# Finding the 256 best positions of eight sample rows: one bit a round on 8 partitions, or four bits a round on 128

**Profiler page.** How to read it: one execution, slowest core, us unless ns; L and a number is a source line. 1 busy time by engine, 2 the same in 40 slices (tenths; PEclk the granted TensorE clock), 3 DMA queues, 4 the chain that set the end, 5 groups by cost and what they waited for, 6 DMA issues and landing times. The chain is left out here.

```text
span 4921.9 us, 47118 instructions
## 1 busy us (share of the span) xinstructions
PE 3652.9 (74%) x15047; PEld 2147.6 (44%) x15048; DVE 1789.0 (36%) x3970; ACT 885.8 (18%) x1625; POOL 593.3 (12%) x813
## 2 busy tenths in 40 slices
PE   5997566754577999499969999154788657499995
PEld 2343333442233444244448887143566423244442
DVE  2000688854332111320046664424554321411113
ACT  1000322221010000110023332013444310100001
POOL 0000422232000000100021111022211110000001
PEclk8999555666788999799979988575788868799997
DMA  6662210002117964312120000141000031476463
GB/s 232 235 206 95 69 42 21 16 29 79 41 49 291 323 235 145 109 66 80 52 76 16 31 31 1 42 108 31 18 15 5 36 108 41 163 278 217 169 217 139
DMA packets 219220, 511.53 MB, mean 104 GB/s; under 512 B 30545, under 2 KB 87722, under 8 KB 212109
## 3 DMA queue, kind: packets, MB, share of 16 engines
q1 hardware_dynamic: 194752, 431.15, 25.5%
q0 software_dynamic: 16768, 52.57, 3.2%
q10 hardware_dynamic: 7504, 25.35, 1.3%
HBM read 440.26 MB, written 80.87 MB: 106 GB/s over the span
## 5 line engine op out<-in xcount | busy, mean ns | idle before, releaser
L785 PE MATMUL z_ps<-w_cols,featT 128*128 128x438 f32 (+1 forms) x1664 | 635.8, 539 | 3.6 <-PEq L114 3.6
L785 PEld LDWEIGHTS z_ps<-w_cols,featT 128*128 128x128 f32 x1664 | 313.3, 191 | 330.3 <-issue 330.3
L2356 PE MATMUL g_ps<-wg,xT 128*128 x736 | 327.5, 598 | 1.7 <-ACT xT L2385 0.8
L2373 PE MATMUL y_ps<-wd,hT 128*128 x736 | 326.8, 597 | 1.3
L2356 PE MATMUL u_ps<-wu,xT 128*128 x736 | 323.4, 592 | 0.0
L812 DVE COPY z_cols<-z_ps 128x438 f32<-128x438 f32 (+1 forms) x52 | 32.1, 617 | 658.0 <-PE z_ps L785 546.8
L2413 DVE TENSOR_TENSOR hid<-sg,u_ps 128x512 f32<-128x512 f32 x46 | 31.6, 686 | 608.1 <-PE u_ps L2356 608.1
L1025 ACT ACTIVATE lg<-lg,nmax 128x128 f32<-128x128 f32 (+7 forms) x192 | 143.7, 748 | 521.0 <-DVE nmax L1010 520.7
L993 PE MATMUL t_ps<-ident,lg 128*128 128x128 f32 x816 | 154.9, 324 | 106.8 <-ACT probT L1032 66.7
L877 PE MATMUL mix_ps<-w_out_cols,featT 128*128 128x512 f32 x512 | 222.6, 595 | 0.0
L2356 PEld LDWEIGHTS g_ps<-wg,xT 128*128 128x128 f32 x736 | 141.2, 192 | 180.0 <-issue 180.0
(11 more groups left out here) (737 smaller groups left out, 5640.9 us busy)
## 6 DMA issues: line engine op xcount, KB each, us to landing
wg<-in_w_expert_gate SPq DMA_DIRECT2D x32, 2048.0 KB, 8.3
wu<-in_w_expert_up SPq DMA_DIRECT2D x32, 2048.0 KB
wd<-in_w_expert_down SPq DMA_DIRECT2D x32, 2048.0 KB
w_ada_later<-in_w_ada SPq DMA_DIRECT2D x40, 1024.0 KB, 5.4
y_slots<-y_rows ACTq DMA_DIRECT2D x46, 512.0 KB, 8.0
cx<-z_even SPq DMA_DIRECT2D x24, 512.0 KB, 4.7
w_cols<-in_o_w_in SPq DMA_DIRECT2D x12, 886.0 KB, 7.0
z_odd<-z_cols SPq DMA_DIRECT2D x48, 221.5 KB
```

What stands on the lines that cost most here:

```text
L785: last = pe.matmul(acc[q % 4][:, 0:n], featT[:, k, m * P:(m + 1) * P], w[i % 2][:, k, 0:n], start=(k == 0), stop=(k == KC - 1))
L2356: last = pe.matmul(ps[:, :], xT[:, j, :], wt[:, ring, j, :].rearrange("p one f -> p (one f)"), start=(j == 0), stop=(j == KC - 1))
L2373: last = pe.matmul(y_ps[:, cols], hT[:, f, :], X.down[:, ring, f, cols] .rearrange("p one f -> p (one f)"), start=(f == 0), stop=(f == FC ...
```

**Old kernel.**

| what | value |
|---|---|
| median of 3 runs | 4928.44 us (4923.95 to 4934.82) |
| the profiled execution: its own time, its span | 4923.68 us, 4921.9 us |
| busy over the span: TensorE, VectorE, ScalarE, GpSimd | 74%, 36%, 18%, 12% |
| granted TensorE clock, mean of the span | 0.819 |
| 1197.2 to 1251.0 us (the search): VectorE busy | 50.50 us of 53.80 |
| the same stretch: TensorE, ScalarE, GpSimd busy; granted clock; DMA share | 0, 0, 0 us; 0.50; 0.00 |
| 1264 to 1290 us (the attention behind it): granted clock | 0.57 |
| 1320 to 1420 us (the output projection and on): TensorE busy; granted clock | 100.00 us of 100.00; 1.00 |

**Task.**

```python
rel = jax.nn.relu(jnp.einsum('bthd,bsd->bths', qi, kidx))
score = jnp.einsum('bths,bth->bts', rel, wi) * (IDX_HEADS * IDX_DIM) ** -0.5
_, idx = lax.top_k(score, n_keep)          # n_keep = min(256, 1025 // 4) = 256
k_sel, v_sel = gather_kv(idx)
...
logits = einsum('bthgd,btnhd->bthgn', qg, k_sel) * HEAD_DIM ** -0.5 + bias
p = masked_softmax(logits, ...)
```

**Modification.** Each sample row's scores are copied by TensorE to 16 partitions (8 rows x 16 copies = 128). In a round the 16 copies of a row try 16 thresholds that differ in the next four bits; VectorE counts for all of them in one pass, compares each count with the number needed, and TensorE sums over a row's 16 copies how many thresholds were low enough. That sum, less one, is the value of the four bits. Eight rounds replace 31 (seven of four bits, one of three). The score rows are read from PSUM, where TensorE left them; the constant tables are made by GpSimd in the first block, and the head weights s_wi are loaded in the mask block.

```diff
+class FourBits:
+    COPIES = P // NB
+    SHIFTS = (27, 23, 19, 15, 11, 7, 3, 0)
+    ROUNDS = len(SHIFTS)
...
+    def tables(self, pool):
...
+        pool.memset(self.same[:, :, :], 1.0).then_inc(filled, 1)
+        pool.memset(self.first[:, :, :], 0.0).then_inc(filled, 1)
+        pool.iota(self.place[:, :], pattern=[[0, 1]], base=0, channel_multiplier=1).then_inc(filled, 1)
+        pool.memset(self.copy[:, :, :], 0.0).then_inc(filled, 1)
+        pool.wait_ge(filled, 4)
+        step(pool.affine_select(out=self.copy[:, :, :], ...), cut)
+        step(pool.affine_select(out=self.same[:, :, :], ...), cut)
+        step(pool.affine_select(out=self.same[:, :, :], ...), cut)
+        step(pool.affine_select(out=self.first[:, :, :], ...), cut)
+
+    def begin(self, dve, step, sem, base):
+        self.base = base
+        for r, shift in enumerate(self.SHIFTS):
+            low = self.COPIES - 1 if shift else 7
+            step(dve.tensor_scalar(self.own[:, r:r + 1], self.place[:, :], low, shift, ALU.bitwise_and,
+                                   ALU.logical_shift_left), sem)
+        step(dve.memset(self.base[:, :], 0), sem)
+        step(dve.tensor_tensor(self.guess[:, :], self.base[:, :], self.own[:, 0:1].bitcast(U32), ALU.bitwise_or), sem)
+
+    def advance(self, dve, step, sem, r, places):
+        shift = self.SHIFTS[r]
+        each = 1.0 if shift else 0.5
+        step(dve.tensor_scalar(self.step[:, :], places[:, :], each, -1.0, ALU.mult, ALU.add), sem)
+        step(dve.scalar_tensor_tensor(self.base[:, :], self.step[:, :], shift, self.base[:, :], ALU.logical_shift_left,
+                                      ALU.bitwise_or), sem)
+        if r + 1 < self.ROUNDS:
+            step(dve.tensor_tensor(self.guess[:, :], self.base[:, :], self.own[:, r + 1:r + 2].bitcast(U32), ALU.bitwise_or), sem)
...
-            score = tile_of(nc, c2, "s_score", [NB, PAST + 1])
-            top = TopByBits(nc, c2, NB, PAST + 1, "s_top")
+            score = tile_of(nc, c2, "s_score", [P, W])
+            top = TopByBits(nc, c2, P, W, "s_top", rank=rank)
...
+                    sp.dma_start(wi[:, :], z[Z_S:Z_S + NB, E_WI:E_BG]).then_inc(wi_loaded, 16)
...
-                    top.begin(dve, step, picked, score[:, :], PAST + 1)
-                    for b in top.BITS:
-                        top.round(dve, step, picked, b, PAST + 1)
-                    top.finish(dve, step, picked, score[:, :], PAST + 1)
+                    dve.wait_ge(copies_made, 1)
+                    copies = s_ps[:, :, :].rearrange("p a n -> p (a n)")[:, 0:W]
+                    top.begin(dve, step, picked, copies, W)
+                    F.begin(dve, step, picked, top.guess[1])
+                    for r in range(F.ROUNDS):
+                        step(dve.tensor_scalar(top.flag[:, :], top.sign[:, :], F.guess[:, :].bitcast(F32), 0.0, ALU.is_ge,
+                                               ALU.add, accum_out=top.count[:, :]), picked)
+                        step(dve.tensor_scalar(F.enough[:, :], top.count[:, :], top.need[:, :], None, ALU.is_ge), enough_made)
+                        dve.wait_ge(places_summed, r + 1)
+                        F.advance(dve, step, picked, r, n_ps[r % 2])
+                    top.finish(dve, step, picked, copies, W)
...
+                    pe.wait_ge(scored, 1 + IDXH)
+                    for i, (a, e) in enumerate(spans):
+                        last = pe.matmul(s_ps[:, i, 0:e - a], F.copy[:, :, :].rearrange("p b j -> p (b j)"), score[0:NB, a:e],
+                                         start=True, stop=True)
+                    last.then_inc(copies_made, 1)
+                    for r in range(F.ROUNDS):
+                        pe.wait_ge(enough_made, r + 1)
+                        pe.matmul(n_ps[r % 2][:, :], F.same[:, :, :].rearrange("p b j -> p (b j)"), F.enough[:, :],
+                                  start=True, stop=True).then_inc(places_summed, 1)
                     pe.wait_ge(mask_made, 1)
                     for i, (a, e) in enumerate(spans):
-                        last = pe.matmul(m_ps[:, i, 0:e - a], expand[:, :], score[:, a:e], start=True, stop=True)
+                        last = pe.matmul(m_ps[:, i, 0:e - a], F.first[:, :, :].rearrange("p b h -> p (b h)"), score[:, a:e],
+                                         start=True, stop=True)
```

More of the change, by code:

```diff
@@ L1747, in page_loads, with __init__ @@
         eng.dma_start(dst(j), cache[page]).then_inc(sem, 16)
+class FourBits:
+    COPIES = P // NB
+    SHIFTS = (27, 23, 19, 15, 11, 7, 3, 0)
+    ROUNDS = len(SHIFTS)
+    def __init__(self, nc, c):
+        self.same = tile_of(nc, c, "s_same_row", [P, NB, self.COPIES])
+        self.copy = tile_of(nc, c, "s_copy_rows", [NB, NB, self.COPIES])
+        self.first = tile_of(nc, c, "s_first_copy", [P, NB, NH])
+        self.place = tile_of(nc, c, "s_copy_place", [P, 1], I32)
+        self.own = tile_of(nc, c, "s_own_bits", [P, self.ROUNDS], I32)
+        self.guess = tile_of(nc, c, "s_bits_guess", [P, 1], U32)
+        self.step = tile_of(nc, c, "s_bits_step", [P, 1], U32)
+        self.enough = tile_of(nc, c, "s_enough", [P, 1])
+        self.sems = signals(nc, c, "same_filled same_cut")
+    def tables(self, pool):
+        filled, cut = self.sems
+        step = InOrder(pool)
+        pool.memset(self.same[:, :, :], 1.0).then_inc(filled, 1)
[3 more added lines that the diff above has]
+        pool.wait_ge(filled, 4)
+        step(pool.affine_select(out=self.copy[:, :, :], in_=self.copy[:, :, :], compare_op=ALU.not_equal, fill=1.0, base=0,
+                                pattern=[[-1, NB], [0, self.COPIES]], channel_multiplier=1), cut)
+        step(pool.affine_select(out=self.same[:, :, :], in_=self.same[:, :, :], compare_op=ALU.is_ge, fill=0.0, base=0,
+                                pattern=[[-self.COPIES, NB], [0, self.COPIES]], channel_multiplier=1), cut)
+        step(pool.affine_select(out=self.same[:, :, :], in_=self.same[:, :, :], compare_op=ALU.is_ge, fill=0.0,
+                                base=self.COPIES - 1, pattern=[[self.COPIES, NB], [0, self.COPIES]],
+                                channel_multiplier=-1), cut)
+        step(pool.affine_select(out=self.first[:, :, :], in_=self.first[:, :, :], compare_op=ALU.not_equal, fill=1.0,
+                                base=0, pattern=[[-self.COPIES, NB], [0, NH]], channel_multiplier=1), cut)
+    def begin(self, dve, step, sem, base):
[14 more added lines that the diff above has]
+            step(dve.tensor_tensor(self.guess[:, :], self.base[:, :], self.own[:, r + 1:r + 2].bitcast(U32), ALU.bitwise_or), sem)
@@ L1758, in stage_even_sample @@
         st = SampleState(nc, c)
-        wi = tile_of(nc, c, "s_wi", [NB, IDXH])
         QiT = tile_of(nc, c, "s_QiT", [HD, NB, IDXH])
         KiN = tile_of(nc, c, "s_KiN", [HD, NB])
-        expand = tile_of(nc, c, "s_expand", [NB, R])
+        F = FourBits(nc, c)
         with ExitStack() as c2:
@@ L1775, in stage_even_sample @@
             i_ps = bank_of(nc, c2, "s_prepi_ps", [HD, 5, NB])
-            sems = signals(nc, c2, "z_loaded w_loaded cleared expand_cut1 expand_made normed mean_made rms_made kn_ready "
+            sems = signals(nc, c2, "z_loaded w_loaded cleared normed mean_made rms_made kn_ready "
                                    "transposed conv_step u_made conv_made stored")
-            (z_loaded, w_loaded, cleared, expand_cut1, expand_made, normed, mean_made, rms_made, kn_ready, transposed,
+            (z_loaded, w_loaded, cleared, normed, mean_made, rms_made, kn_ready, transposed,
              conv_step, u_made, conv_made, stored) = sems
@@ L1807, in _ @@
                     pool.memset(st.scale[:, :], 1.0).then_inc(cleared, 1)
-                    pool.memset(expand[:, :], 1.0).then_inc(cleared, 1)
                     pool.memset(st.Qz[:, :, :], 0.0).then_inc(cleared, 1)
[L1810 to L1815, removed]
+                    pool.wait_ge(cleared, 3)
+                    F.tables(pool)
                     pool.wait_ge(z_loaded, 32)
@@ L1851, in _ @@
                          mean_made)
-                    step(dve.tensor_scalar(wi[:, :], zs[:, E_WI:E_BG], (IDXH * HD) ** -0.5, None, ALU.mult), normed)
                     dve.wait_ge(rms_made, 1)
@@ L1867, in _ @@
                     dve.wait_ge(transposed, 1)
-                    dve.wait_ge(cleared, 4)
+                    dve.wait_ge(cleared, 3)
                     for kv in range(NKV):
@@ L1875, in _ @@
                     dve.tensor_copy(KiN[:, :], i_ps[:, IDXH, :])
-            clear_signals(nc, sems)
+            clear_signals(nc, sems + F.sems)
         KV = tile_of(nc, c, "s_KV", [P, NB * PAGES, A_KV])
@@ L1889, in stage_even_sample @@
         with ExitStack() as c2:
-            rel = tile_of(nc, c2, "s_rel_rows", [NB, IDXH, PAST + 1])
-            score = tile_of(nc, c2, "s_score", [NB, PAST + 1])
-            top = TopByBits(nc, c2, NB, PAST + 1, "s_top")
+            W = PAST + 1
```

(25 more changed lines are left out.)

**Forecast.** The prediction took VectorE's serial search to bound its stage: 29.2 us saved less 7 given back made 22 us off 4928.4, so 4906.5 us, with 8 chances in 10 between 4896 and 4917.

**Effect.** New time over old: 0.9957, so close to no change.

| | before | after |
|---|---|---|
| median | 4926.18 us (8 runs, 4923.86 to 4934.82) | 4904.18 us (8 runs, 4890.49 to 4915.51) |
| the profiled execution: its time, its span | 4923.68 us, 4921.9 us | 4900.85 us, 4899.3 us |
| from the issue of s_rel's load to the issue of s_S's load (the mask block) | 78.95 us | 55.47 us |
| the search alone, first count to the product behind the last round | 53.61 us | 22.75 us |
| from the issue of the output projection's load to the end | 3628.5 us | 3628.1 us |

The ratio of the times is 0.9957, with a 95% interval of 0.9945 to 0.9970: about 21 us less, between 15 and 27. The medians differ by 22.0 us.

What follows compares the result with a forecast made beforehand.

Steps and rivals of the forecast that it cites:

- VectorE alone sets the end there: In the search, 31 serial VectorE rounds take 53.6 us while TensorE and DMA rest; what they lose, the kernel should lose.
- A pass costs the same on 128 partitions as on 8: In the search's counting pass, only the free size counts; 1,025 elements on 8 partitions set its 1.27 us.
- The price of a round: In the new search, a round was to take about 3.05 us, so eight rounds 24.4 us.
- the trip through TensorE: In each new round, a two-pass product was to take 0.93 us from first weight load to its reader's start.
- What is given back: Around the search, added work in the mask block was to cost 7 us together.
- The spread of the scores: Before the search, spreading scores over partitions was to cost 3.9 us, by the mask's spread.
- Two scaled passes out of PSUM: In the mask block, two passes reading PSUM, not SBUF, were to take some 1.3 us each against 0.74, costing 1.1.
- The ten small preparing operations: In preparing the search, ten small operations less one memset were to cost 1.5 us.
- Clearing four more semaphores: In the mask block, clearing four more semaphores was estimated at about 0.5 us.
- The small load of the head weights: In the mask block, this load was to run beside the larger one of s_rel; no cost was named.
- The tables cost nothing: On GpSimd, making the new tables was to fall into its wait for loads, with no time added.
- The way to a slower kernel: In the output projection and experts, TensorE's low clock granted longer could lose 30 us, giving 4936 us; slower: 0.03.

**Why the prediction was right, and which terms were off.**

**The main cause.** The kernel became about 22 us faster because the search for the 256th score needs 8 rounds in a row in place of 31: the search went from 53.61 to 22.75 us, and 7.4 us of the 30.9 were given back around it. Half as many bits a round (16 rounds) made the search 45.78 us; the old 31 rounds on the new 128-partition layout made it 54.76 us, and that kernel took 4932.27 us, 6.5 us more than the kernel before in the same series (4925.8).

**VectorE alone sets the end there.** Held. It was said that nothing but the chain of VectorE operations counts in this stage, so that what the chain loses the kernel loses. The block lost 23.5 us, the span of the profiled execution 22.6, the medians 22.0. From the output projection on both traces take 3628 us. That they agree so closely is partly luck, as that part took from 3624 to 3631 us in the three further profiles; so is a difference of the medians that meets the 22 forecast, as its interval reaches from 15 to 27 us. The time came out 2.3 us below the 4906.5 forecast because the sum started from a median of three runs, 4928.4 us, where eight gave 4926.2.

**A pass costs the same on 128 partitions as on 8.** Held: 1.28 us against 1.27 for 1,025 elements. The Trainium skill, page "VectorE: DVE Perf Modes", section "Why `tensor_reduce` can't reduce along partition axis", calls the 128 lanes independent pipelines without a path across; these two times agree. The change gives the sum over a row's copies, which lie on 16 partitions, to TensorE; no run tried it another way.

**The price of a round.** Forecast 3.05 us, measured 2.87. The term that was mis-sized is the trip through TensorE: 0.93 us was taken from an index product, and measured were 0.70 us. That product stood right behind products of 512 columns, and its own MATMUL begins only 0.66 us after its first weight load (kernel before):

```profile
1180.12 0.08 PEld L1625 LDWEIGHTS s_new_ps<-s_KiT,s_Qib 64*4 64x4 f32 x1 [0.35 <-issue]
1180.78 0.23 PE L1625 MATMUL s_new_ps<-s_KiT,s_Qib 64*4 64x1 f32 x2
```

In the search TensorE is idle when the comparison ends, and weight load and MATMUL start together (both at 1207.21 us in the round shown). The miss was partly made up by the comparison with its handoff, 0.27 us for the 0.22 forecast. Over eight rounds, the last with one operation fewer, the search took 22.75 us where 24.4 were forecast, so 30.9 us were saved for the 29.2 said.

**What is given back.** Forecast 7 us, measured 7.4. The spread of the scores cost 4.1 us (3.9 said). Two scaled passes out of PSUM cost 0.55 us more each, 1.1 together, as said. The ten small preparing operations, a memset among them, took 1.8 us for the 1.5 said. Clearing four more semaphores cost about 0.3 us for 0.5: from the end of VectorE's last copy to the next block's first load it took 1.12 us for 0.84. Two terms were missed. The small load of the head weights was said to run beside the larger one, and it does, being issued 0.39 us behind it; but VectorE's first operation now waits for it and starts 0.08 us later, no more than such loads differ from trace to trace (3.71 us with the unused products, 3.81 before, 3.89 now), and the scaling of these weights, which moved into this block and which the forecast did not name, takes 0.19 us more. And the mask's product to its reader took 0.37 us less, with a granted clock of 0.59 over it in place of 0.50. Within this sum the errors nearly cancel; the block came out 23.5 us shorter for the 22 forecast, mostly by the cheaper trip through TensorE.

The two scaled passes, one before the search and one behind it, went from 0.74 us out of SBUF to 1.29 out of PSUM. They also went from 8 partitions to 128, but a like pass that reads SBUF in both kernels took 0.68 and 0.70 us. The Trainium skill, page "VectorE: DVE Perf Modes", section "Why PSUM operands drop a tier", says that an operand in PSUM holds VectorE to one float32 element a cycle; the 1.29 us against 0.74 agree. The counting pass shows no such step: 1.21 to 1.28 us from SBUF, 1.23 to 1.29 from PSUM.

**The tables cost nothing.** Held. It was said that GpSimd makes the new tables while it waits for loads. They end at 1080.53 us, GpSimd then still waits 2.09 us for a load (3.78 before), and its block takes 21.7 us in both traces, from the issue of its first load to that of the next block's.

**The way to a slower kernel**, TensorE granted its low clock for longer from the output projection on, did not come: there the mean granted clock is 0.85 in both traces, and the time 3628 us. The old search with eight unused TensorE products set into it took 4922.72 us, 0.9996 of the kernel before (0.9984 to 1.0008), and the attention behind it 27.7 us against 28.3; its part from the output projection on took 3630.9 us, also at 0.85.

**What stays open.** With two bits a round the block grew by 24.9 us over that of the change, but the whole time only by 18.3; in the two profiled executions 4.0 of the missing 6.6 us lie from the output projection on and 0.7 in the attention. The part from the output projection on took 3628.5 us before and 3628.1 with the change, 3624.1 with two bits a round, 3628.6 with the old search on 128 partitions and 3630.9 with the unused products. What makes it vary was not tried. The kernel before by itself varies over 25 us in 25 runs.

**What to carry to other kernels.**

A serial search that uses 8 of 128 partitions can buy fewer rounds with the idle ones: the pass costs the same, and the price is a sum across partitions, here 0.7 us by TensorE, and a few small operations in each round. Work it out per round first: a round of 2.87 us for four bits is 0.72 a bit against 1.73, but at two bits it is 1.43, and there the 7.8 us saved in the search were less than the 9.3 us paid around it. When only one block of a long kernel changes, cut the block in both traces at the same events and let the pieces add up; it resolves what whole times with 25 us of scatter cannot.

**What the runs showed of the hardware.**

A two-pass float32 product with 128x128 weights and one column takes 0.59 us at the granted clock of 0.50 (1.2 GHz), and its reader on VectorE starts 0.70 us after the first weight load. Eight such products within 22.75 us, or 16 within 45.78 us, did not lift the granted clock in the search from 0.50.

In the change the clock rose within the mask's product: 0.50 up to its start, 0.59 over it, and 3.42 us for the product. In the kernel before, with the old search on 128 partitions, with 16 rounds and with the unused products it took 3.78 or 3.79 us at 0.50. One trace shows this rise; what brought it was not tried.
